# Loading the input in two column halves, with the norm's squares by halves and its row sums after the fourth quarter

### Which function is being tuned?

```python
def rms_norm(x, g):
    xf = x.astype(jnp.float32)
    y = xf * lax.rsqrt(jnp.mean(xf * xf, axis=-1, keepdims=True) + EPS)
    return (y * g.astype(jnp.float32)).astype(x.dtype)

def hybrid_layer(x, pos, conv_prev, attend, norm_attn, w_in, ...):
    n = rms_norm(x, norm_attn)
    p = n @ w_in          # split into q, k, v, qi, ki, wi, u
    q, k, qi, ki = rope(...)
    a = attend(q, k, v, qi, ki, wi)
    c, conv_new = conformer_conv(u, ...)
    h = x + jnp.concatenate([a, c], axis=-1) @ w_out
    n2 = rms_norm(h, norm_ffn)
    return h + (jax.nn.silu(n2 @ w_gate) * (n2 @ w_up)) @ w_down
```

### What was edited?

Each row tile is loaded in two halves of 1024 columns. Behind each half of the input come the weights for that half of the contraction (the first half's weights go ahead of the input's second half). The squares of each half are taken in place, in the steps of the second and the fourth quarter, and their two sums are added on VectorE. The square root, the reciprocal and the diagonal matrices come after the last step, and the matmuls that spread them, with the transposes of constants, come after the fourth quarter of the first products instead of the third.

```diff
@@ sync
-            for i in range(5):
-                sp.dma_start(xN[i][0:tok[i], :], x_rows[i]).then_inc(s_xn[i], 16)
-            sp.wait_ge(s_xn[3], 16)
             for hf in range(2):
+                cols = slice(D // 2 * hf, D // 2 * hf + D // 2)
+                for i in range(5):
+                    if hf:
+                        sp.wait_ge(s_xn[i], 16)
+                    sp.dma_start(xN[i][0:tok[i], cols], x_rows[i][:, cols]).then_inc(s_xn[i], 16)
                 load(Unit(-1, 2 + 2 * hf), w_in[:, UK * hf:UK * hf + UK, COL_KI:COL_KI + KIW], cols=KIW)
                 load(Unit(-1, 3 + 2 * hf), col(w_in, COL_QI, hf))
@@ gpsimd
-            pool.wait_ge(s_xn[4], 16)
+            pool.wait_ge(s_xn[4], 32)
             pool.dma_start(tab[:, :, :], a["c_rope"]).then_inc(s_const, 16)
...
-            pool.wait_ge(s_ssq, 5)
+            pool.wait_ge(s_ssq, 11)
@@ scalar
-            def squares(i):
-                act.wait_ge(s_xn[i], 16)
-                if i >= 1:
-                    act.wait_ge(s_ssq, i)
-                nc.scalar.activation(junk[0:tok[i], :], xN[i][0:tok[i], :], ACT.Square,
-                                     accum_out=stat[0:tok[i], 8 + i:9 + i]).then_inc(s_ssq, 1)
+            def squares(i, hf):
+                act.wait_ge(s_xt, 10 * hf + i + 6)
+                half = xN[i][0:tok[i], D // 2 * hf:D // 2 * hf + D // 2]
+                nc.scalar.activation(half, half, ACT.Square,
+                                     accum_out=stat[0:tok[i], 8 + 16 * hf + i:9 + 16 * hf + i]).then_inc(s_ssq, 1)
...
                 if n >= 1:
                     x_high(n - 1)
-                if n <= 2:
-                    squares(n)
-                if n in (6, 8):
-                    squares(n // 2)
-                if n == 9:
-                    act.wait_ge(s_ssq, 5)
-                    nc.scalar.activation(stat[:, 16:21], stat[:, 8:13], ACT.Sqrt, ...).then_inc(s_sqrt, 1)
+                if kb % 2:
+                    squares(i, kb // 2)
                 if n in (5, 10):
                     hi(Unit(-1, 2 if n == 5 else 4), KIW)
                     hi(Unit(-1, 3 if n == 5 else 5))
             x_high(19)
+            hi(Unit(-1, 6))
+            act.wait_ge(s_ssq, 11)
+            nc.scalar.activation(stat[:, 16:21], stat[:, 8:13], ACT.Sqrt, ...).then_inc(s_sqrt, 1)
+            hi(Unit(-1, 7))
             act.wait_ge(s_ct, 2)
             nc.scalar.copy(vec[:, 16:56], ps[:, 4, 0:40]).then_inc(s_cc, 1)
             nc.scalar.copy(cw[:, :, :], ...).then_inc(s_cc, 1)
-            for q in range(4, 6):
-                hi(Unit(-1, 2 + q))
             act.wait_ge(s_mm, 3)
             nc.scalar.copy(halves(kiraw[:, :]), acc(1, 0, 80)).then_inc(s_ev, 1)
@@ vector
-                if n == 11:
-                    (wait for the root, reciprocal, five diagonal matrices)
...
             x_low(19)
+            dve.wait_ge(s_ssq, 10)
+            ve.tensor_tensor(stat[:, 8:13], stat[:, 8:13], stat[:, 24:29], ALU.add).then_inc(s_ssq, 1)
+            lo(Unit(-1, 6))
+            (wait for the root, reciprocal, five diagonal matrices)
             dve.wait_ge(s_const, 16 * 11)
...
-            lo(Unit(-1, 6))
             dve.wait_ge(s_sums, 1)
@@ tensor
-                    if kb == 0:
-                        pe.wait_ge(s_xn[i], 16)
+                    if kb in (0, 2):
+                        pe.wait_ge(s_xn[i], 16 * (kb // 2 + 1))
...
-                if kb == 2:
+                if kb == 3:
                     pe.wait_ge(s_pool, 1)
                     pe.wait_ge(s_rd, 5)
                     pe.wait_ge(s_xe, 20)
```

More of the change, by code:

```diff
@@ L186, in build @@
         xT = at("xT", [P, 2, 4, NT], F32, S0)
-        junk = at("junk", [P, D], F32, 40960)
         vecN = at("vecN", [40, P], F32, S0 + 25600)
@@ L916, in _ @@
                     x_high(n - 1)
-                if n <= 2:
-                    squares(n)
-                if n in (6, 8):
-                    squares(n // 2)
-                if n == 9:
-                    act.wait_ge(s_ssq, 5)
-                    nc.scalar.activation(stat[:, 16:21], stat[:, 8:13], ACT.Sqrt, bias=stat[:, 0:1], scale=1.0 / D
-                                         ).then_inc(s_sqrt, 1)
+                if kb % 2:
+                    squares(i, kb // 2)
                 if n in (5, 10):
@@ L928, in _ @@
             x_high(19)
+            hi(Unit(-1, 6))
+            act.wait_ge(s_ssq, 11)
+            nc.scalar.activation(stat[:, 16:21], stat[:, 8:13], ACT.Sqrt, bias=stat[:, 0:1], scale=1.0 / D
+                                 ).then_inc(s_sqrt, 1)
+            hi(Unit(-1, 7))
             act.wait_ge(s_ct, 2)
@@ L1388, in _ @@
             x_low(19)
+            dve.wait_ge(s_ssq, 10)
+            ve.tensor_tensor(stat[:, 8:13], stat[:, 8:13], stat[:, 24:29], ALU.add).then_inc(s_ssq, 1)
+            lo(Unit(-1, 6))
+            dve.wait_ge(s_sqrt, 1)
+            ch.link(ve.reciprocal(stat[:, 16:21], stat[:, 16:21]))
+            for t in range(5):
+                ve.tensor_scalar(diag[0:tok[t], t, 0:tok[t]], ident[0:tok[t], 0:tok[t]],
+                                 stat[0:tok[t], 16 + t:17 + t], None, ALU.mult).then_inc(s_rd, 1)
             dve.wait_ge(s_const, 16 * 11)
```

### What did one profiled run look like?

One profiled execution on the slowest core, in us unless ns is written; L12 is line 12 of the kernel. 1 busy time (PEld: TensorE's weight loads), 2 busy tenths in 40 slices (PEclk: granted clock), 3 DMA queues, 4 the chain that ended last, 5 costly groups with the idle time before them and its releaser, 6 DMA issues.

```text
span 2352.1 us, 48247 instructions
## 1 busy us (share of the span) xinstructions
PE 2280.8 (97%) x17570; PEld 2187.4 (93%) x17572; DVE 1798.9 (76%) x2551; ACT 1020.5 (43%) x1506; POOL 522.8 (22%) x550
## 2 busy tenths in 40 slices
PE   7999999999988999899999999999999999999998
PEld 6976999998758998899999999999999999999998
DVE  5688999997633458778777777777777878787997
ACT  6153444333542224444444444444444555554544
POOL 2324899750460002010010010100101011000000
PEclk9999999999999999999999999999999999999999
DMA  7414233322696443344344443444434487686843
GB/s 263 121 32 123 72 80 81 103 58 89 183 307 191 132 131 112 102 136 126 108 121 126 126 128 102 134 126 124 118 110 138 140 198 211 170 216 168 241 108 104
DMA packets 461905, 320.81 MB, mean 136 GB/s; under 512 B 23579, under 2 KB 436755, under 8 KB 461104
## 3 DMA queue, kind: packets, MB, share of 16 engines
q1 hardware_dynamic: 443472, 276.73, 41.0%
q0 software_dynamic: 18320, 42.60, 7.4%
HBM read 269.56 MB, written 50.54 MB: 136 GB/s over the span
## 4 chain that ended last, share of the span: by engine, by line
PE 79%; DVE 7%; issue 5%; POOL 3%; ACT 3%; DMA 2%; SPq 0%; DVEq 0%; POOLq 0%; ACTq 0%
PE ps L2508 54%; PE ps L2130 10%; PE ps L2145 5%; POOL y L782 3%; PE ps L2149 2%; PE ps L2419 1%; DVE wl L1900 1%; DVE opH L1917 1%; PE ps L2249 1%; PE ps L2393 1%; PE ps L2439 1%; ACT tap L1014 1%; PE ps L2375 1%; DVE wr L1893 1%; DMA xN<-in_x_prompt 1%
## 5 line engine op out<-in xcount | busy, mean ns | idle before, releaser
L2508 PE MATMUL ps<-opX,wp 128*128 128x272 f32 x7392 | 935.0, 289 | 11.5 <-ACT t L1195 6.6
L2508 PEld LDWEIGHTS ps<-opX,wp 128*128 128x128 f32 x7392 | 933.6, 189 | 12.6 <-ACT t L1195 6.8
L2508 PE MATMUL ps<-opH,wh 128*128 128x272 f32 x2464 | 464.2, 288 | 9.7 <-DVE wl L1900 6.0
L1869 DVE TENSOR_TENSOR wp<-wr,wp 128x1024 fp32r<-128x1024 f32 x264 | 319.9, 1225 | 190.6 <-ACT wp L1168 188.3
L2130 PE MATMUL ps<-xs,whi 128*128 128x272 f32 (+1 forms) x2368 | 396.7, 289 | 5.7 <-POOL wlo L772 2.3
L2508 PEld LDWEIGHTS ps<-opH,wh 128*128 128x128 f32 x2464 | 385.5, 188 | 13.7 <-issue 6.0
L2508 PE MATMUL ps<-opH,wl 128*128 128x272 f32 x1232 | 354.1, 287 | 0.0
L1168 ACT CAST wp<-wr 128x1024 fp32r<-128x1024 f32 x264 | 273.6, 1053 | 175.2 <-DVE wr L1862 131.1
L2130 PEld LDWEIGHTS ps<-xs,whi 128*128 128x128 f32 (+1 forms) x2368 | 335.6, 188 | 8.5 <-issue 3.0
L2130 PE MATMUL ps<-xs,wlo 128*128 128x272 f32 (+1 forms) x1184 | 245.5, 289 | 0.0
L2508 PEld LDWEIGHTS ps<-opH,wl 128*128 128x128 f32 x1232 | 231.5, 188 | 0.0
(11 more groups left out here) (340 smaller groups left out, 2688.3 us busy)
## 6 DMA issues: line engine op xcount, KB each, us to landing
wr<-in_w_gate SPq DMA_DIRECT2D x88, 512.0 KB, 5.1
wr<-in_w_up SPq DMA_DIRECT2D x88, 512.0 KB, 7.1
raw<-in_w_in SPq DMA_DIRECT2D x72, 512.0 KB, 3.9
wr<-in_w_down SPq DMA_DIRECT2D x96, 384.0 KB, 5.5
rawH<-hid_dram SPq DMA_DIRECT2D x21, 816.0 KB, 7.5
raw<-in_w_out SPq DMA_DIRECT2D x32, 512.0 KB, 5.3
xT_dram<-part POOLq DMA_DIRECT2D x24, 544.0 KB, 6.8
hid_dram<-hid SPq DMA_DIRECT2D x88, 136.0 KB, 1.8
```

The lines of the kernel that those rows point to most:

```text
L1869: ve.tensor_tensor(w[:, 1, :, :], src[:, :, :], w[:, 0, :, :].bitcast(F32), ALU.subtract).then_inc(s_wlo, 1)
L2508: ins = te.matmul(prod_bank(par, i), w[:, t, :], op[:, x, t, :], start=(i in (0, 1, 3) and t == 0 and w is whi_ and x == 0), stop=(t == kk ...
```

### What were the times without the change?

| what | us |
|---|---|
| median of 3 runs | 2353.43 |
| lowest and highest run | 2352.74, 2359.5 |
| the profiled execution's own time | 2353.74 |
| its span in the trace | 2352.1 |
| TensorE matmuls busy | 2280.8 (97%) |
| VectorE busy | 1798.9 (76%) |
| ScalarE busy | 1020.5 (43%) |

### What happened to the run time?

Run time stayed within half a per cent, up by 0.33%.

The changed kernel takes 2361.64 us in the median (2360.43 to 2362.8) against 2353.43 us: 8.2 us slower, a ratio of 1.0033 with a 95% interval of 1.0024 to 1.0043. The profiled execution took 2362.8 us with a span of 2361.2 us.

What follows compares the result with a forecast made beforehand. TensorE's start was taken to bound the first 57 us: 7 us earlier, less about 3.5 us for ScalarE's longer quarters and 1.1 us for the new wait, gains 2.4 us of 2353.4: 2351.0 us, range 2346.5 to 2355.0.

Steps and rivals of the forecast that it cites:

- the unlikely side: Turned input's stores, behind the rotary table, land too late for ScalarE's third quarter; fourth slips beyond 50 us; 2356 us.
- The earlier start: Start of TensorE: first weights pass before the input's second half; first product at 14 to 15 us, 7 us earlier.
- ScalarE's longer quarters: First products: with half squares in ScalarE's queue a quarter takes about 10 us; costs about 3.5 us of the gain.
- The new wait: Behind the fourth quarter: next tile needs the kiraw copy, now after the vec and cw copies; TensorE stands about 1.1 us.

Runs made afterwards that it cites:

- both orders changed: Changed kernel with the first store before the rotary table and the kiraw copy before the vec and cw copies: 2355.32 us, ratio 1.0008.

### Why was the prediction wrong?

The prediction said 2.4 us gained, 2351.0 us, and gave a slowdown over 0.3% a chance of 0.05. Measured were 8.2 us lost.

**The main cause.** The first quarter of the turned input is stored from a buffer that ScalarE must write again for the third quarter. In the changed kernel this store was issued at 24.99 us instead of 19.78 us and landed at 34.6 us, and ScalarE waited 8.38 us for it. The last cast that the second quarter needs comes behind this eviction in ScalarE's program, so TensorE stood for 7.58 us between the first and the second quarter. With the first store put ahead of the rotary table in GpSimd's queue and nothing else changed, the changed kernel took 2353.98 us instead of 2361.64 us, level with the kernel before (ratio 0.9999, 0.9989 to 1.0009). That shows the cause and its size.

**The step that failed** was to keep this store for the unlikely side: "still issued behind the rotary table", it might push the fourth quarter beyond 50 us and end at 2356 us. The place in the queue was seen, but the sum had no term for the store: it took the landing as given and priced only engines. Even the unlikely case looked for the harm at the fourth quarter; it came before the second, and was 7.58 us of idle TensorE. Two things moved against each other. The table's load waits for the sampled rows, which are now the last transfer of the input's second half, behind 0.8 MB of weights: they were there at 21.6 us instead of 16.6 us. And ScalarE, sooner fed, was ready for the buffer at 26.2 us instead of 30.7 us. The kernel before had 2.2 us of slack at this point, which the trace shows (landing at 28.5 us) and which the prediction didn't work out.

**The earlier start: half of what was said.** The first product was put at 14 to 15 us, 7 us earlier; it came at 18.45 us, 3.6 us earlier. The first halves did not land in half the time: from 8.5 to 15 us the transfers moved 275 GB/s where whole rows alone had moved 400 GB/s. And ScalarE ran the first half's squares of one row tile, 1.06 us, before the casts of the weights.

**ScalarE's longer quarters: right in size, in part luck in the time.** With the squares in it a quarter was put at about 10 us of ScalarE; with the first store out of the way it took 9.9 us (36.71 to 46.57 us). (The 8.2 us put beside it for TensorE stands in no row of the kernel before: TensorE was busy 10.0, 8.5 and 6.7 us in its first three quarters.) The fourth quarter's products were put at 44 to 47 us. In that run they began at 46.94 us; in the changed kernel as it stands, at 53.72 us. But two errors cancel there: the first product came 4 to 5 us later than forecast, at 19.26 us, and from it to the fourth quarter it took 27.7 us, 1.88 us of them idle, where the forecast has 29 to 33 us. The sum was wrong in itself, too: it compared with 50.0 us in the kernel before, where the norm's row (the matmuls that spread the norm's factors) and the constants, 2.1 us, were already done. That part of the gain was counted although it only moved; without it 0.3 us of the 2.4 us would have been left.

**The new wait: right in place and size, incomplete in cost.** The copy of kiraw, the first tile, out of the accumulators that the next tile needs held TensorE for 1.05 us, forecast 1.1 us. Behind it the clock stood at its lower level until 66.9 us, which cost 1.6 us more. And this wait hid a second one. With that copy put in front of the two small ones, the changed kernel gained nothing (2364.05 us): TensorE then stood 1.91 us for VectorE's rotation, which cannot start before the norm's row. With the norm's row put behind the fourth quarter in the kernel before, and two weight casts ahead of the small copies, that kernel took 2357.26 against 2354.51 us, a ratio of 1.0014 (1.0004 to 1.0024).

This is why even with the first store ahead of the table the change gives nothing. In that trace the first product starts at 19.26 us, 2.8 us earlier than before, yet the tile after the first products starts at 56.22 us against 56.06 us, with the idle 1.88 us before the fourth quarter and the 1.05 us behind it on the way. The 1.88 us follow a wait of 1.89 us for the second store, which in that run is still issued behind the table, at 27.86 us. What the change is worth with both stores ahead of it was not measured.

### What carries over to other kernels?

When loads are moved earlier, follow every buffer of the stage to the transfer that frees it, and work out its slack: the landing now, the landing after, and when the engine that wants it will be there. An engine that issues transfers does it in the order of its program: here a load that nobody needed for 30 us, put ahead of a store that frees a buffer, held that buffer for as long as the load's own wait. The same holds for the engine that waits: work of the quarter before, behind the waiting eviction in ScalarE's program, stood with it. When a small step is moved later (here the norm's row), look at all that reads its result, not only at the engine that does it: mending the first wait here only uncovered the next.

### What did the runs show of the hardware?

With narrow weights among the input's halves the transfers moved less in the same time, at no smaller busy share. In the windows from 8.5 to 15.0 us, the changed kernel and then the kernel before (the last two columns are the DMA share and GB/s):

```profile
8.50:15.00 6.50, 4.22 (x20) 3.35 (x20) 3.83 (x6) 4.00 (x8) 0.00 (x0) 1.00 1.14 275
```

```profile
8.50:15.00 6.50, 2.23 (x8) 1.43 (x8) 1.99 (x4) 5.59 (x9) 0.00 (x0) 1.00 1.06 400
```

The first weights have rows of 320 bytes (80 columns) and 512 bytes, the halved input rows of 4 KB. The Trainium skill, in DMA: Bandwidth & Descriptors, section Specifications, asks for at least 512 bytes a transfer for the full rate. The trace agrees in direction (2,241 packets under 512 bytes from 2 to 21.6 us, against 257 from 2 to 16.7 us before). The halving of the input's rows is not the reason: from 15 to 20 us, when the changed kernel moved almost only such rows (481 of 615 packets, nearly all of the 1.99 MB), the rate was 399 GB/s. In the kernel before, where weights moved almost alone (17 to 20 us), it was 310 GB/s; with halves and weights together in the changed kernel (9 to 13 us) it was 244 GB/s. Why the two together are slower than either is not shown.

A stop of TensorE of 1.05 us was followed by the lower clock in the changed kernel (four matmuls in 1.11 us instead of 0.67 us), but not in the kernel before with the row moved alone, where the same wait of 1.05 us was followed by 0.66 us. In the former TensorE had also stood idle for 1.13 us before the fourth quarter. A stop of 1.88 us before the fourth quarter was followed by the higher clock with the first store moved alone (0.66 us), and by the lower one with both orders changed (1.11 us). The runs do not settle what makes the difference. The clock is read here from the lengths of the matmuls: the PEclk column shows 1.00 from 18.45 to 28.60 us in the changed kernel, though four matmuls took 1.11 us there up to 22.1 us.
